# Turning values, keys and memory rows inside neighbouring stages, and attention alternating by head

## The chip, the cores and the metric

The kernel runs on one core of one Trainium2 chip. The metric is the device time of one execution in microseconds. Five engines work side by side and meet through semaphores: PE (TensorE: matrix products and transposes, which write PSUM), DVE (VectorE), ACT (ScalarE), POOL (GpSimd) and SP, which here only issues transfers.

## What is computed

One inference step of a decoder layer, in float32, for a prompt of 1,024 tokens and 64 sample tokens (1,088 columns in all). The change touches two pieces:

```
z = rmsnorm(x, g_mix) @ w_in ; aq, ak, av, ... = split(z)
for (window, dilation) in ((128,1), (512,4), (2048,16)):        # 8 heads of 64
    o, lse = softmax(aq @ ak.T / 8 - slope * distance) @ av     # three groups merged by their sums
win_k_prompt, win_v_prompt = ak, av  as rows (token, head * 64)
mem_k, mem_v = rmsnorm(mem) @ w_ck, rmsnorm(mem) @ w_cv         # 256 memory tokens, outputs too
q = rmsnorm(h) @ w_cq                                           # then attention over the memory
```

## The kernel before

Activations lie transposed: features on the 128 partitions, tokens along the free dimension. A projection gives one block of 128 output features at a time. For each of eight 128-row pieces of the weight block, `products` (line 250) issues three passes (high by high, low by high, high by low) over 384, 384 and 320 tokens, so 72 matmuls (line 257) to a block, or 24 for the memory's 256 tokens. SP loads the weights (`proj_load`, 194), DVE splits them in a high and a low part (`split_at`, 202) and scales each block out of PSUM (`take`, 213). Blocks alternate between two weight slots and two sets of three PSUM banks, 0 to 2 and 3 to 5. `proj_tensor` (291) runs blocks in pairs, the first pair written out if a hook stands before its pieces.

The order of the work is written out by hand, engine by engine, at the end of the file. Where stages share buffers, all engines wait for each other at a meeting (`Chain.meet`, 180: the engine drains, counts up `phase_done` and waits until four engines have).

**Keys and values.** Queries, then keys and values (one projection of 8 blocks, `akv`) are made. After a meeting, `kv_turn_tensor` (485) turns them into rows, 4 transposes per tile of 128 tokens, 9 tiles of keys and 9 of values, 72 transposes over four PSUM banks. ACT copies each tile out (`kv_turn_scalar`, 495), keys into a stage of four slots that wait for the stores before them, values into `vtok`, which attention reads. SP issues the bias table of the first head pair and then all stores (`kv_store`, 509). A second meeting follows.

**Attention.** 32 units, (head pair p, query block qb), go through a pipeline. PE, at step u: `scores` of unit u for both heads (565, banks 0 to 3), `values` of unit u-3 (589, banks 6 and 7), `turn` of unit u-2, which transposes the probabilities of head 0 and then head 1 (577, banks 4 and 5 in turn, up to four key tiles to a bank). DVE: `logits` of u (adds the bias table, finds the row's extreme, line 623), `scale` of u-1 by the reciprocal of its sum (632), and it copies the result of u-3 out (637). ACT: `exponentials` of u-1 for head 0 and head 1 (659), then `take` of u-2 for head 0 and head 1 (667), which frees banks 4 and 5. A unit has qb+1 key tiles, so the steps grow over eight units and then start again.

**Memory.** Keys and values of the memory are two projections of 8 blocks, `mk` and `mv2`. After a meeting `mkv_turn_tensor` (1754) makes 32 transposes in eight banks, ACT copies them out (1765), another meeting follows, and the projection `cq` begins with the sums of its norm (`sums_hooks`, 356, line 338).

Of the kernel before, what the change touches and what calls it, by code (L numbers as in the profile page):

```python
# [13 lines left out]
P = 128  # L14
D = 1024
KB = D // P
SEQ = 1024
# [67 lines left out]
def build(nc, A, O):  # L85
    with ExitStack() as ctx:
# [394 lines left out]
        k_stage = cut(WRT, 0, 4, AW)  # L481
        kv_turned, kv_taken = sem("kv_turned"), sem("kv_taken")
        k_stored = [sem(f"k_stored{i}") for i in range(4)]

        def kv_turn_tensor(pe):
            for g in range(2 * TT):
                t, which = g // 2, g % 2
                n = P if t < TT - 1 else NS
                if g >= 4:
                    pe.wait_ge(kv_taken, g - 3)  # L490
                for j in range(NP):
                    mm = nc.tensor.transpose(PS[0:n, g % 4, j * P:(j + 1) * P], akv[:, NP * which + j, t * P:t * P + n], IDENT[:, :])
                mm.then_inc(kv_turned, 1)

        def kv_turn_scalar(act):
            act.wait_ge(xt_stored, 16)
            for g in range(2 * TT):
                t, which = g // 2, g % 2
                n = P if t < TT - 1 else NS
                act.wait_ge(kv_turned, g + 1)  # L500
                if which == 0:
                    if t >= 4:
                        act.wait_ge(k_stored[t % 4], 16 * (t // 4))
                    out = k_stage[0:n, t % 4, :]
                else:
                    out = vtok[:, t, :] if t < TT - 1 else VNEW[:, :]
                nc.scalar.activation(out, PS[0:n, g % 4, :], ACT.Copy).then_inc(kv_taken, 1)

        def kv_store(sp):

            bias_load(sp, 0)
            wk, wv = (O[n][0].rearrange("(t p) h d -> p t (h d)", p=P) for n in ("win_k_p", "win_v_p"))
            for t in range(TT):
                sp.wait_ge(kv_taken, 2 * t + 1)
                if t < TT - 1:
                    sp.dma_start(wk[:, t, :], k_stage[:, t % 4, :]).then_inc(k_stored[t % 4], 16)
                    sp.wait_ge(kv_taken, 2 * t + 2)
                    stored(sp.dma_start(wv[:, t, :], vtok[:, t, :]))
                else:
                    sp.wait_ge(kv_taken, 2 * t + 2)  # L520
                    for b in range(DB):
                        rows = slice(b * DT, (b + 1) * DT)
                        sp.dma_start(O["win_k_s"][b, PAST:PAST + DT].rearrange("t h d -> t (h d)"),
                                     k_stage[rows, t % 4, :]).then_inc(k_stored[t % 4], 16)
                        stored(sp.dma_start(O["win_v_s"][b, PAST:PAST + DT].rearrange("t h d -> t (h d)"), VNEW[rows, :]))
            for i in range(4):
                sp.wait_ge(k_stored[i], 16 * (len(range(i, TT - 1, 4)) + (DB if i == (TT - 1) % 4 else 0)))
            mark["kv"] = stores[0]

        def q_wide_pool(pool):  # L530
            chains["pool"](nc.gpsimd.memset(QX[:, :, :, :], 0.0))
# [6 lines left out]
            chains["pool"](nc.gpsimd.tensor_copy(KNEW[:, :, :], ak[:, :, SEQ:N]))  # L538
# [25 lines left out]
        def att_tensor(pe):  # L564
            def scores(u):

                p, qb = UNITS[u]
                if u:
                    pe.wait_ge(logit_ready, 2 * u)
                for g, n in key_groups(u):  # L570
# [6 lines left out]
            def turn(u):  # L577
                for e in range(2):
                    pe.wait_ge(prob_scaled, 2 * u + e + 1)
# [2085 lines left out]
```

## Time and profile before

| what | value |
|---|---|
| median of 3 runs (lowest, highest) | 2062.66 us (2059.22, 2066.27) |
| the profiled execution's own time | 2058.03 us |
| its span, first to last instruction | 2056.2 us |
| PE busy, share of the span | 1940.2 us, 94% |
| DVE, ACT, POOL busy | 939.7, 424.2, 70.6 us |
| chain that ended last, by engine | PE 87%, DVE 5%, ACT 3%, DMA 2% |
| mean granted clock of TensorE | 0.974 |

The time is 1.8 us more than the span. A timeline row gives start, duration, engine, line, operation, output<-input, count, and in brackets how long the engine was idle before it and who ended that. Several like instructions in a row are merged into one with their count. The granted clock is a share of the full 2.4 GHz, so 0.50 is the lower level of 1.2 GHz.

### The profile page before, as it was taken

To read this page: it belongs to the slowest core of one execution; us is meant where nothing else is said; L and a number is where in the kernel's file an instruction comes from. 1 tells how busy PE (TensorE), PEld (TensorE's weight loads), DVE (VectorE), ACT (ScalarE), POOL (GpSimd) and SP (SyncE) were. 2 spreads that over 40 slices of the span, in tenths; PEclk is the share of its full clock that TensorE was granted. 3 is DMA by queue.
4 is the path that set the end of the run, shared out by engine and by line. 5 is a ranking of instruction groups with operands and counts; after the bars stand their busy time and mean duration, and the time that the engine had idled before them with its cause. 6 is when DMAs were issued, how large, how long until landed. Compare 5 with 4: busy or idle time off the path is not lost.

```text
span 2056.2 us, 30359 instructions
## 1 busy us (share of the span) xinstructions
PE 1940.2 (94%) x13210; PEld 1834.1 (89%) x13210; DVE 939.7 (46%) x1619; ACT 424.2 (21%) x804; POOL 70.6 (3%) x79
## 2 busy tenths in 40 slices
PE   8998887999897889989999999999999999999997
PEld 7996657999886569989977999999999999999997
DVE  6223673566376357781244235433333333333354
ACT  5004672011221351211043112010010001000026
POOL 0000003000011300300000000000000000000000
PEclk9999999999987999999999999999999999999998
DMA  6105801111164972153054111111111111112112
GB/s 227 52 20 210 287 1 46 51 41 33 61 227 171 411 293 64 50 143 93 31 205 144 31 41 42 48 34 52 41 51 33 45 52 45 36 39 59 36 36 87
DMA packets 165622, 188.56 MB, mean 92 GB/s; under 512 B 15663, under 2 KB 153423, under 8 KB 160794
## 3 DMA queue, kind: packets, MB, share of 16 engines
q1 hardware_dynamic: 164282, 157.89, 23.4%
q10 hardware_dynamic: 1248, 29.36, 3.7%
q8 instruction: 67, 1.10, 0.2%
q14 instruction: 25, 0.20, 0.0%
HBM read 170.46 MB, written 50.33 MB: 107 GB/s over the span
## 4 chain that ended last, share of the span: by engine, by line
PE 87%; DVE 5%; ACT 3%; DMA 2%; issue 1%; SPq 0%; DVEq 0%; ACTq 0%
PE psum L257 65%; PE psum L268 2%; PE psum L2254 2%; PE psum L573 2%; PE psum L1389 1%; PE psum L1854 1%; PE psum L1875 1%; PE psum L597 1%; PE psum L1093 1%; PE psum L585 1%; PE psum L277 1%; PE psum L1404 1%; ACT wide L667 1%; PE psum L1083 1%; DVE weights_lo L210 1%
## 5 line engine op out<-in xcount | busy, mean ns | idle before, releaser
L257 PE MATMUL psum<-x_lo,weights_hi 128*128 128x384 f32 (+1 forms) x2208 | 488.2, 329 | 0.0
L257 PE MATMUL psum<-x_hi,weights_hi 128*128 128x384 f32 (+1 forms) x2016 | 446.8, 329 | 8.6 <-DVE weights_lo L210 4.8
L257 PE MATMUL psum<-x_hi,weights_lo 128*128 128x384 f32 (+1 forms) x2016 | 445.5, 329 | 0.0
L208 DVE CAST weights_hi<-weights_raw 128x1024 fp32r<-128x1024 f32 (+1 forms) x138 | 92.3, 669 | 700.9 <-PE psum L257 678.8
L257 PEld LDWEIGHTS psum<-x_lo,weights_hi 128*128 128x128 f32 x2208 | 378.5, 188 | 0.0
L257 PEld LDWEIGHTS psum<-x_hi,weights_hi 128*128 128x128 f32 x2016 | 345.4, 188 | 9.5 <-issue 5.4
L257 PEld LDWEIGHTS psum<-x_hi,weights_lo 128*128 128x128 f32 x2016 | 345.7, 188 | 0.0
L210 DVE TENSOR_TENSOR weights_lo<-weights_raw,weights_hi 128x1024 fp32r<-128x1024 f32 (+1 forms) x138 | 162.1, 1174 | 4.7
L2170 ACT ACTIVATE scratch<-scratch 128x1088 f32<-128x1088 f32 x22 | 24.5, 1116 | 418.7 <-DVE scratch L2184 418.7
L257 PE MATMUL psum<-hidden_hi,weights_hi 128*128 128x384 f32 (+1 forms) x432 | 95.2, 328 | 0.0
L257 PE MATMUL psum<-hidden_lo,weights_hi 128*128 128x384 f32 (+1 forms) x432 | 95.2, 328 | 0.0
L257 PE MATMUL psum<-hidden_hi,weights_lo 128*128 128x384 f32 (+1 forms) x432 | 95.2, 328 | 0.0
L2172 ACT ACTIVATE hidden_hi<-scratch 128x1088 fp32r<-128x1088 f32 x22 | 24.5, 1113 | 260.3 <-DVE scratch L2195 260.3
L257 PEld LDWEIGHTS psum<-hidden_hi,weights_lo 128*128 128x128 f32 x432 | 73.8, 188 | 0.0
L257 PEld LDWEIGHTS psum<-hidden_lo,weights_hi 128*128 128x128 f32 x432 | 73.8, 188 | 0.0
L257 PEld LDWEIGHTS psum<-hidden_hi,weights_hi 128*128 128x128 f32 x432 | 73.8, 188 | 0.0
L242 DVE TENSOR_TENSOR residual_T<-psum,residual_T 128x384 f32<-128x384 f32 (+1 forms) x96 | 45.2, 528 | 24.4 <-PE psum L257 24.4
L219 DVE TENSOR_TENSOR wide<-psum,scratch 128x384 f32<-128x384 f32 (+1 forms) x72 | 33.9, 527 | 38.5 <-PE psum L257 38.4
L667 ACT ACTIVATE wide<-psum 128x512 f32<-128x512 f32 (+3 forms) x96 | 42.0, 488 | 42.6 <-PE psum L585 42.6
L573 PE MATMUL psum<-wide 64*128 64x512 f32 (+3 forms) x192 | 42.7, 551 | 7.1 <-DVE small L623 4.6
L597 PEld LDWEIGHTS psum<-wide 128*64 128x64 f32 x576 | 30.9, 137 | 18.5 <-ACT wide L667 9.9
L257 PE MATMUL psum<-cross_hi,weights_hi 128*128 128x384 f32 (+1 forms) x192 | 42.4, 329 | 2.9 <-DVEq L183 2.9
(362 smaller groups left out, 2427.5 us busy)
## 6 DMA issues: line engine op xcount, KB each, us to landing
weights_raw<-in_w_in_dram SPq DMA_DIRECT2D x28, 512.0 KB, 3.7
work<-in_cache_win_k_dram SPq DMA_DIRECT2D x6, 2048.0 KB, 12.4
weights_raw<-in_w_gate_dram SPq DMA_DIRECT2D x22, 512.0 KB, 3.7
weights_raw<-in_w_up_dram SPq DMA_DIRECT2D x22, 512.0 KB, 3.7
work<-in_cache_win_v_dram ACTq DMA_DIRECT2D x5, 2048.0 KB, 11.3
weights_raw<-in_w_down_dram SPq DMA_DIRECT2D x24, 384.0 KB, 3.2
weights_work<-in_cache_mem_k_dram SPq DMA_DIRECT2D x8, 1024.0 KB, 4.9
work<-in_cache_mem_v_dram SPq DMA_DIRECT2D x8, 1024.0 KB, 8.5
```

Source lines behind the costliest of these rows:

```text
L208: nc.vector.tensor_copy(whi[:, w, 0:nk, :], raw[:, w, 0:nk, :]).then_inc(w_high, 1)
L210: nc.vector.tensor_tensor(wlo[:, w, 0:nk, :], raw[:, w, 0:nk, :], whi[:, w, 0:nk, :].bitcast(F32), ALU.subtract)\
L219: last = nc.vector.tensor_tensor(out, src, r, ALU.mult)
L242: last = nc.vector.tensor_tensor(out, PS[:, 3 * ((n0 + j) % 2) + c, 0:w], out, ALU.add)
L257: mm = nc.tensor.matmul(PS[:, 3 * s + c, 0:n], w[:, slot, k0 + k], x[part][:, k0 + k, t0:t0 + n], start=(k == 0 and w is whi and part == 0 ...
L268: nc.tensor.matmul(PS[:, 3 * s + c, 0:n], w[:, slot, k0 + k], x[0][:, k0 + k, t0:t0 + n], start=(k == 0 and w is whi), stop=False)
L573: mm = nc.tensor.matmul(PS[:, 2 * e + g, 0:n * P], aq[rows, p, qb * P:(qb + 1) * P], ak[rows, p, 512 * g:512 * g + n * P], start=True, sto ...
L597: mm = nc.tensor.matmul(PS[HD * e:HD * e + HD, 6 + u % 2, 0:P], vtok[:, j, (2 * p + e) * HD:(2 * p + e + 1) * HD], prob_T[:, u % 2, e, j * ...
L667: nc.scalar.activation(prob_T[:, u % 2, e, 512 * g:512 * g + n * P], PS[:, 4 + i % 2, 0:n * P], ACT.Copy)\
L2170: nc.scalar.activation(silu_g[:, q % 2], silu_g[:, q % 2], ACT.Silu).then_inc(silu_done, 1)
L2172: nc.scalar.activation(ghi[:, i], silu_g[:, q % 2], ACT.Copy).then_inc(h_high, 1)
L2254: mm = nc.tensor.matmul(PS[:, i % 4, 0:w], wk[:, k], x[:, k, t0:t0 + w], start=(k == 0 and a == 0), stop=(k == LK - 1 and a == 2))
```

## The change

Values are projected before keys (two projections of 4 blocks). The 36 transposes of the values stand ahead of the pieces of the keys' second block, in banks 6 and 7. The 36 of the keys stand in the first three steps of attention, three tiles to a step, after that step's scores; ACT copies them out before its exponentials. The keys' stage has nine slots, so nothing waits for a store before it; the first four lie where the second bias table is to land, and the result of the second head pair waits for their stores. The two meetings are gone; the first bias table is issued when the last block of keys is complete.

In attention, PE does half of `values`, `turn` of head 0, the other half, `turn` of head 1. ACT does exponential and copy of head 0, then of head 1.

For the memory, the 16 transposes of `mk` go into the second block of `mv2` and the 16 of `mv2` into the second block of `cq`, four to a group, and both meetings are gone.

```diff
+        def v_turn_hook(pe):
+            def before(k):
+                if k == 0:
+                    pe.wait_ge(z_taken, NB["akv"] + NP)
+                    pe.wait_ge(rnorm_ready, J["x"][1] + 1)
+                for t in ((k,) if k < KB - 1 else (k, k + 1)):
+                    if t >= 2:
+                        pe.wait_ge(av_taken, t - 1)
+                    kv_turn(av, t).then_inc(av_turned, 1)
+            return before
...
+        def k_turn_tensor(pe, tiles):
+            for t in tiles:
+                if t >= 2:
+                    pe.wait_ge(ak_taken, t - 1)
+                elif t == 0:
+                    pe.wait_ge(av_taken, TT)
+                    pe.wait_ge(z_taken, NB["akv"] + 2 * NP)
+                kv_turn(ak, t).then_inc(ak_turned, 1)
...
         def kv_store(sp):
+            sp.wait_ge(z_ready, NB["akv"] + 2 * NP)
             bias_load(sp, 0)
...
             for u in range(len(UNITS) + 3):
                 if u < len(UNITS):
                     scores(u)
-                if u >= 3:
-                    values(u - 3)
-                if 2 <= u < len(UNITS) + 2:
-                    turn(u - 2)
+                if u < 3:
+                    k_turn_tensor(pe, range(3 * u, 3 * u + 3))
+                elif u == 3:
+                    pe.wait_ge(ak_taken, TT)
+                for e in range(2):
+                    if u >= 3:
+                        values(u - 3, e)
+                    if 2 <= u < len(UNITS) + 2:
+                        turn(u - 2, e)
...
             for u in range(len(UNITS) + 2):
-                if 1 <= u <= len(UNITS):
-                    exponentials(u - 1, 0)
-                    exponentials(u - 1, 1)
-                if u >= 2:
-                    take(u - 2, 0)
-                    take(u - 2, 1)
+                if u < 3:
+                    k_turn_scalar(act, range(3 * u, 3 * u + 3))
+                for e in range(2):
+                    if 1 <= u <= len(UNITS):
+                        exponentials(u - 1, e)
+                    if u >= 2:
+                        take(u - 2, e)
...
+        def mk_turn_hook(pe):
+            def before(k):
+                if k == 0:
+                    pe.wait_ge(z_taken, NB["mk"] + KB)
+                if k % 2 == 0:
+                    mkv_turn(pe, k // 2)
+            return before
+        def mv_turn_hook(pe):
+            def before(k):
+                if k == 2:
+                    pe.wait_ge(z_taken, NB["mv2"] + KB)
+                    pe.wait_ge(rnorm_ready, J["cross"][1] + 1)
+                if 2 <= k < 6:
+                    mkv_turn(pe, k + 2)
+            return before
...
-            proj_tensor(pe, (xhi, xlo), 8, NB["akv"])
-            c.meet()
-            kv_turn_tensor(pe)
-            c.meet()
+            proj_tensor(pe, (xhi, xlo), 4, NB["akv"])
+            proj_tensor(pe, (xhi, xlo), 4, NB["akv"] + NP, before_first=lambda k: None, before_second=v_turn_hook(pe))
...
-            proj_tensor(pe, (mhi, mlo), 8, NB["mv2"], MCH)
-            c.meet()
-            mkv_turn_tensor(pe)
-            c.meet()
-            proj_tensor(pe, (xhi, xlo), 8, NB["cq"], before_first=sums_hooks(pe, nacc, sq_summed, J["cross"][0] + KB, 2, 0, 2, J["cross"][2]))
+            proj_tensor(pe, (mhi, mlo), 8, NB["mv2"], MCH, before_first=lambda k: None, before_second=mk_turn_hook(pe))
+            pe.wait_ge(mkv_taken, 4)
+            proj_tensor(pe, (xhi, xlo), 8, NB["cq"], before_first=sums_hooks(pe, nacc, sq_summed, J["cross"][0] + KB, 2, 0, 2, J["cross"][2]),
+                        before_second=mv_turn_hook(pe))
```

On PE at the end of the keys' projection and the start of attention the order was, with the semaphores that each waits for in brackets (line 492 turns keys and values, line 573 makes scores, line 585 turns probabilities):

```order
L492 MATMUL psum<-ident,wide 64x128 [waits kv_taken]
L492 MATMUL psum<-ident,wide 64x128 x3
L573 MATMUL psum<-wide 128x128 [waits phase_done]
L573 MATMUL psum<-wide 128x128
L573 MATMUL psum<-wide 128x256 [waits logit_ready]
L573 MATMUL psum<-wide 128x256
L573 MATMUL psum<-wide 128x384 [waits logit_ready]
L573 MATMUL psum<-wide 128x384
L585 MATMUL psum<-ident,scratch 128x128 [waits prob_scaled]
L585 MATMUL psum<-ident,spare 128x128 [waits prob_scaled]
```

and it is now (line 593 makes scores, line 490 turns):

```order
L593 MATMUL psum<-wide 128x128 [waits z_taken]
L593 MATMUL psum<-wide 128x128
L490 MATMUL psum<-ident,wide 128x128 [waits z_taken,av_taken]
L490 MATMUL psum<-ident,wide 128x128 x7
L490 MATMUL psum<-ident,wide 128x128 [waits ak_taken]
L490 MATMUL psum<-ident,wide 128x128 x3
L593 MATMUL psum<-wide 128x256 [waits logit_ready]
L593 MATMUL psum<-wide 128x256
L490 MATMUL psum<-ident,wide 128x128 [waits ak_taken]
L490 MATMUL psum<-ident,wide 128x128 x3
```

The first scores no longer stand behind the meeting, and the keys' transposes stand between the first three scores, each tile from the third on waiting for ACT's copy.

On ACT, where the unit with eight key tiles has its exponentials (line 659) and the unit before it is copied out (line 667), the order was:

```order
L659 ACTIVATE scratch,small<-scratch,small 128x1024 [waits logit_ready] x2
L667 ACTIVATE wide<-psum 128x512 [waits pt_ready,o_ready]
L667 ACTIVATE wide<-psum 128x384 [waits pt_ready]
L667 ACTIVATE wide<-psum 128x512 [waits pt_ready]
L667 ACTIVATE wide<-psum 128x384 [waits pt_ready]
```

and it is now (lines 689 and 697):

```order
L689 ACTIVATE scratch,small<-scratch,small 128x1024 [waits logit_ready]
L697 ACTIVATE wide<-psum 128x512 [waits pt_ready,o_ready]
L697 ACTIVATE wide<-psum 128x384 [waits pt_ready]
L689 ACTIVATE scratch,small<-scratch,small 128x1024 [waits logit_ready]
L697 ACTIVATE wide<-psum 128x512 [waits pt_ready]
L697 ACTIVATE wide<-psum 128x384 [waits pt_ready]
```

The second exponential moved behind the first head's copies and ahead of the second head's.

On PE in the second block of `mv2` (line 1792 turns the memory's keys) it now stands so:

```order
L1792 MATMUL psum<-ident,wide 128x128 [waits z_taken,w_split]
L1792 MATMUL psum<-ident,wide 128x128 x3
L257 MATMUL psum<-mem_hi,weights_hi 128x256
L257 MATMUL psum<-mem_lo,weights_hi 128x256
L257 MATMUL psum<-mem_hi,weights_lo 128x256
L257 MATMUL psum<-mem_hi,weights_hi 128x256
L257 MATMUL psum<-mem_lo,weights_hi 128x256
L257 MATMUL psum<-mem_hi,weights_lo 128x256
L1792 MATMUL psum<-ident,wide 128x128 x4
```

Before, all 32 stood behind the last block of `mv2`, between two meetings.

## Rows read from the trace of the kernel before

**Rows 1.** The page's head and its first part (busy time by engine).
```profile
span 2056.2 us, 30359 instructions
...
PE 1940.2 (94%) x13210; PEld 1834.1 (89%) x13210; DVE 939.7 (46%) x1619; ACT 424.2 (21%) x804; POOL 70.6 (3%) x79
```
**Rows 2.** The chain of waits: start, duration, what (the first three projections).
```profile
48.46 120.00 PE psum L257 x720
```
**Rows 3.** Timeline from 165 to 200 us, all engines.
```profile
168.48 1.42 DVE L219 TENSOR_TENSOR wide<-psum,scratch 128x384 f32<-128x384 f32 x3 [10.57 <-PE psum L257]
169.98 0.37 SPq L553 DMA_DIRECT2D weights_work<-in_prompt_bias_dram  x1
...
170.00 5.51 PE L492 MATMUL psum<-ident,wide 128*128 128x128 f32 x48 [1.56 <-DVEq L183]
...
171.28 0.59 ACT L507 ACTIVATE wide<-psum 128x512 f32<-128x512 f32 x1
...
182.63 0.49 PE L573 MATMUL psum<-wide 64*128 64x128 f32 x4 [2.01 <-ACTq L183]
...
188.44 2.08 PE L573 MATMUL psum<-wide 64*128 64x512 f32 x4 [0.53 <-DVE small L623]
...
196.27 1.56 PE L573 MATMUL psum<-wide 64*128 64x512 f32 x8 [0.29 <-DVE small L623]
```
**Rows 4.** The bias table's transfer issued at 170.0 us, from issue to landing.
```profile
DMA to landing us min/median/max: 5.5/5.5/5.5
```
**Rows 5.** Stretches: length, busy time (count) of PE, PEld, DVE, ACT, POOL; clock, DMA share, GB/s.
```profile
172.00:176.00 4.00, 3.51 (x32) 3.19 (x30) 0.00 (x0) 2.80 (x6) 0.69 (x3) 1.00 1.03 402
187.00:190.00 3.00, 2.47 (x8) 0.80 (x6) 1.89 (x8) 1.68 (x6) 0.00 (x0) 0.50 0.26 48
921.00:923.00 2.00, 0.99 (x5) 0.99 (x6) 0.91 (x1) 0.00 (x0) 0.00 (x0) 0.61 0.00 0
```
**Rows 6.** Waits in 220 to 252.5 us, one head pair: total us, times, longest.
```profile
PE psum L585 <- ACT wide L667: 1.8, 3, 0.7
PE psum L585 <- DVE spare L632: 0.8, 1, 0.8
PE psum L573 <- DVE small L623: 0.7, 2, 0.5
PE psum L597 <- ACT wide L667: 0.3, 1, 0.3
```
**Rows 7.** PE's timeline in the same head pair, around its widest unit.
```profile
236.82 1.99 PE L573 MATMUL psum<-wide 64*128 64x512 f32 x8
238.73 1.31 PE L597 MATMUL psum<-wide 128*64 128x128 f32 x20
239.98 0.88 PE L585 MATMUL psum<-ident,scratch 128*128 128x128 f32 x6
241.47 0.85 PE L585 MATMUL psum<-ident,scratch 128*128 128x128 f32 x6 [0.62 <-ACT wide L667]
242.25 0.49 PE L573 MATMUL psum<-wide 64*128 64x128 f32 x4
```
**Rows 8.** ACT's and DVE's timelines there.
```profile
240.73 0.87 ACT L667 ACTIVATE wide<-psum 128x512 f32<-128x512 f32 x2 [1.11 <-PE psum L585]
...
242.90 1.15 ACT L659 ACTIVATE scratch<-scratch,small 128x1024 f32<-128x1024 f32 x1
```
**Rows 9.** PE's and DVE's timelines at the end of the memory's projections.
```profile
917.97 0.28 PE L257 MATMUL psum<-mem_hi,weights_lo 128*128 128x256 f32 x1
922.01 5.09 PE L1758 MATMUL psum<-ident,wide 128*128 128x128 f32 x32 [3.75 <-DVEq L183]
928.03 1.98 PE L338 MATMUL psum<-scratch,ones 128*128 128x512 f32 x4 [0.93 <-ACTq L183]
...
912.60 0.69 DVE L208 CAST weights_hi<-weights_raw 128x1024 fp32r<-128x1024 f32 x1 [0.41 <-PE psum L257]
...
917.92 0.42 DVE L219 TENSOR_TENSOR wide<-psum,wide 128x256 f32<-128x256 f32 x1
```

More of the change, by code:

```diff
@@ L495, in kv_turn_scalar @@
[L495 to L498, printed above, removed]
-                n = P if t < TT - 1 else NS
[L500 to L507, printed above, removed]
+        k_stage = [cut(WRT, AW * t, AW) for t in range(4)] + [cut(HB, 1792 + AW * t, AW) for t in range(TT - 4)]
@@ new lines, in build, with kv_turn @@
+        av_turned, av_taken, ak_turned, ak_taken = (sem(n) for n in ("av_turned", "av_taken", "ak_turned", "ak_taken"))
+        k_stored = [sem(f"k_stored{i}") for i in range(2)]
+        K_STORES = [len(range(i, TT - 1, 2)) + (DB if i == (TT - 1) % 2 else 0) for i in range(2)]
+        def kv_turn(src, t):
+            n = P if t < TT - 1 else NS
+            for j in range(NP):
+                mm = nc.tensor.transpose(PS[0:n, 6 + t % 2, j * P:(j + 1) * P], src[:, j, t * P:t * P + n], IDENT[:, :])
+            return mm
@@ new lines, in v_turn_hook, with v_turn_scalar @@
+        def v_turn_hook(pe):
[8 more added lines that the diff above has]
+            return before
+        def v_turn_scalar(act):
+            act.wait_ge(xt_stored, 16)
+            for t in range(TT):
+                n = P if t < TT - 1 else NS
+                act.wait_ge(av_turned, t + 1)
+                nc.scalar.activation(vtok[:, t, :] if t < TT - 1 else VNEW[:, :], PS[0:n, 6 + t % 2, :], ACT.Copy).then_inc(av_taken, 1)
@@ new lines, in k_turn_tensor, with k_turn_scalar @@
+        def k_turn_tensor(pe, tiles):
[6 more added lines that the diff above has]
+                kv_turn(ak, t).then_inc(ak_turned, 1)
+        def k_turn_scalar(act, tiles):
+            for t in tiles:
+                n = P if t < TT - 1 else NS
+                act.wait_ge(ak_turned, t + 1)
+                nc.scalar.activation(k_stage[t][0:n], PS[0:n, 6 + t % 2, :], ACT.Copy).then_inc(ak_taken, 1)
@@ L526, in kv_store @@
-            for i in range(4):
-                sp.wait_ge(k_stored[i], 16 * (len(range(i, TT - 1, 4)) + (DB if i == (TT - 1) % 4 else 0)))
+            sp.wait_ge(av_taken, TT)
+            for t in range(TT - 1):
+                stored(sp.dma_start(wv[:, t, :], vtok[:, t, :]))
+                sp.wait_ge(ak_taken, t + 1)
+                sp.dma_start(wk[:, t, :], k_stage[t]).then_inc(k_stored[t % 2], 16)
+            sp.wait_ge(ak_taken, TT)
+            for b in range(DB):
+                rows = slice(b * DT, (b + 1) * DT)
+                sp.dma_start(O["win_k_s"][b, PAST:PAST + DT].rearrange("t h d -> t (h d)"),
+                             k_stage[TT - 1][rows]).then_inc(k_stored[(TT - 1) % 2], 16)
+                stored(sp.dma_start(O["win_v_s"][b, PAST:PAST + DT].rearrange("t h d -> t (h d)"), VNEW[rows, :]))
@@ L528, in kv_store @@
+            for i in range(2):
+                sp.wait_ge(k_stored[i], 16 * K_STORES[i])
             mark["kv"] = stores[0]
         def q_wide_pool(pool):
+            pool.wait_ge(z_taken, NB["akv"] + 2 * NP)
             chains["pool"](nc.gpsimd.memset(QX[:, :, :, :], 0.0))
@@ L2208, in build @@
         y_turned, y_taken, f_gain, y_scaled = sem("y_turned"), sem("y_taken"), sem("final_gain"), sem("y_scaled")
-        y_stored = [(k_stored[i], 16 * len(range(i, TT - 1, 4)) + (16 * DB if i == (TT - 1) % 4 else 0)) for i in range(2)]
+        y_stored = [(k_stored[i], 16 * K_STORES[i]) for i in range(2)]
         def last_split(dve, j):
@@ L2477, in _ @@
             token_norms_scalar(act)
[L2478 to L2480 removed]
+            v_turn_scalar(act)
             att_scalar(act)
```

128 lines of the change are left out of this document (55 added, 73 removed).

## Prediction

> **What bounds the kernel now.** I read the page first: the span is 2056.2 us and PE is busy for 94% of it [rows 1], so only stretches in which PE stands still, or does work twice as slowly as it could, have anything to give. The diff points at three places, and I read each by PE's timeline and then by who ended PE's waits. (1) The projections end at 48.46 + 120.00 = 168.46 us [rows 2], and the first scores come at 182.63 [rows 3]: between them lie a meeting, 72 transposes and another meeting. (2) Attention: in 32.5 us, about one head pair, PE waits 1.8 + 0.8 us before transposes of the second head, 0.3 before values and 0.7 before scores [rows 6]. I count the 0.8 with ACT's, though DVE is named: the turn needs a bank that ACT empties only after two exponentials. (3) The memory's last product starts at 917.97, the sums of `cq` at 928.03 [rows 9]. Elsewhere the change moves nothing that PE waits for.
>
> **Price of a transpose.** Back to back 48 take 5.51 us, 0.115 us each [rows 3], at the full clock (172 to 176 us [rows 5]); just after PE stood still, 5 take 0.99, 0.2 each, at a clock of 0.61 (921 to 923 us [rows 5]). One set among products keeps the dense price, since its loads queue like any other's: I take 0.115. The Trainium skill (TensorE: Matmul & The Clock Gate, Part 4: PE-mode transpose) says that the full rate does not engage in transpose mode. The trace differs: 32 transposes, with nothing else on PE, ran in 172 to 176 us at a clock of 1.00. By that page each would cost about 0.2, a rival below.
>
> **The start of attention.** Before, unit 5's scores stand at 196.27, 27.8 us after the projections' end [rows 2, 3]; by then either order has settled. Now:
> - The values' 36 transposes lengthen PE's tenth block by 36 x 0.115 = 4.1 us. ACT copies a tile in 0.59 [rows 3], a tile comes every 1.96 us (nine products of 0.167 and four transposes), so PE does not wait. DVE and SP are ahead there.
> - Count T from the new end of the projections. DVE's last block takes 1.42 [rows 3], so keys are whole at T = 1.5. The bias table, hidden until now behind the transposes, is issued at T = 0 and lands 5.5 later [rows 4]; DVE's first logits wait for it, and with them everything on DVE. This is the wait that replaces the meetings. Under it PE turns keys' tiles 0 to 2 (T = 1.5 to 4.1) and waits.
> - First logits done at 6.0. Now I price PE at the half clock, which is what the trace shows for a thinly used start (0.50 in 187 to 190 us [rows 5]): scores at 0.52 a key tile (unit 3's four took 2.08 [rows 3]), a tile's four transposes at 0.8. Scores of unit 1 to 7.0, three tiles to 9.4, unit 2's scores to 11.0, three tiles to 13.4, two short turns to 14. Unit 3's scores stand at T = 14; before, at 188.44, 20.0 after the end.
> - ACT is now late: it copies nine tiles at 0.6 and then owes four exponentials and copies, until T = 16.9; values of unit 0 wait for that. From unit 4 (17.4) the clock is full, as it was before from about the same distance; unit 5's scores come at T = 20.6.
> - So 27.8 becomes 4.1 + 20.6 = 24.7: **-3.1 us**. Bounds: at the full clock these six tiles give back 24 x 0.085 = 2.0 and the two scores half of their 2.6, together -6.4; with the clock low for two units longer (a score step of 2.08 would else be about half) and a table some 3 us later through the stores queued behind it, +2. I take the middle one, as it is priced from the same stage.
> - The second table waits for the keys' stores, whose last ones can be issued only when ACT has copied the ninth tile, by the working above some 18 us after the old end. It is needed 20 us later and the first took 5.5: covered; without that cover it would cost its 5.5.
>
> **Attention by head.** I replay the widest unit, T = 0 where PE starts its scores (236.82 [rows 7]). Before: scores to 1.9, values 1.25, turn of head 0 to about 4.0, wait of 0.62 for the bank, turn of head 1 from 4.65, next scores at 5.43. Now: scores to 1.9; two of five key tiles of the values to 2.4; turn of head 0 to 3.2; its bank is copied by 3.75 (a copy of four tiles is 0.6 [rows 3]); the rest of the values to 3.9; turn of head 1 starts unhindered and ends at 4.7: next scores 0.7 earlier. But ACT, done with head 0 at 4.0, runs head 1's exponential, 1.15 [rows 8], before it may copy head 1 (0.87): free at 6.0. The next unit has one key tile, its scores end at 5.2, and its values wait 0.8 for that copy where they waited 0.3. So part is given back. Step by step through the eight units in the same manner the lead is 0.85 us two units on, stays near 0.7 through the middle units, where scores wait for DVE's logits as before, and is 1.3 a period later: 4 x 1.3 = **-5.2 us**. Bounds: all of ACT's waits gone, 4 x (1.8 + 0.8 + 0.3) = -11.6; the other end is that the late exponential delays DVE (below). PE's work itself is the same: halves of values are the same matmuls.
>
> **The memory.** From the last product's end, 917.97 + 0.28, to the sums at 928.03 are 9.8 us. Products can follow at once: the splits are done, and the last take that the bank needs ends at 918.34 [rows 9]: 9.7 us go. Added are 32 x 0.115 = 3.7: 16 in the second block of `cq`, where PE is the bound, count in full; 16 in `mv2`, where DVE sets the pace and waited only 0.41 for PE [rows 9], count in full as well, because a later block makes DVE as late. ACT's copies find it idle, and its norm is ready before the second block. 9.7 - 3.7 = **-6.0 us**. Bounds: `mv2`'s half hidden after all, -7.8; each of four groups kept waiting for a copy of 0.6, -3.6. The stores of the memory's rows are issued later now, behind six loads of `cq`; POOL waits for them after `cq`, some 40 us later: covered.
>
> **Sum.** -3.1 - 5.2 - 6.0 = -14.3 us. The profiled execution took 2058.0, so 2043.7; the median of the runs shown is 4.6 above it, which I keep: 2062.7 - 14.3 = 2048.4, say **2048.5**.
>
> **Rivals.**
> - *More than forecast.* The start at the full clock and all of ACT's waits gone: -6.4 - 11.6 - 7.8 = -25.8, 2037; halfway from the forecast, 2043. For it: PE, DVE and ACT all have idle time in attention. Against: the give-back above. Chance 0.12.
> - *ACT's strict order eats attention's part, and the table the start's.* Only the memory's 6.0 is left: 2056.7. For it: ACT waits for PE before each head's copies (1.11 at the widest unit [rows 8]), and that wait now stands before an exponential. Chance 0.13.
> - *Slower.* The same exponential goes late enough that DVE waits for it before it scales, and DVE's next logits, which stand behind that, hold PE's next scores. In a wide unit the chain is scores 1.9, half of the values 0.5, turn 0.8, copy 0.8, exponential 1.15, scale 0.85: 6.0, and the next logits are wanted when the next scores end, 4.7 + 1.9 = 6.6. It decides where this margin of 0.6 is lost. If the four wide units of each head pair overshoot by 1.5, attention loses 16 x 1.5 = 24 instead of gaining 5.2: 2062.7 + 24 - 9.1 = 2077.6. Chance 0.06.
> - *Transposes among products at half clock.* 36 + 32 at 0.2 instead of 0.115 cost 5.8 more: 2054.3. This is the rule named above, which the rows speak against. Chance 0.03.
> - *The forecast*, 2043 to 2055: 0.66.
>
> **How the numbers follow.** 0.3%, 6.2 us, is about what a measurement of this kernel can tell from no change: faster is below 2056.5. Forecast, the first and the fourth rival lie there (0.81) and a little of the second; most of the second is within it, 0.11; slower 0.06 for the third and a little for a mishap at the start: 0.82, 0.11, 0.07. The range holds the forecast's bounds, half of the first rival and most of the second: 2041 to 2058.
>
> **What would show it.** Right: no gap of over 2 us on PE between the projections and the first scores, then DVE's first logits ended by the table some 6 us after the last product; PE's waits on ACT before line 604's transposes (585 before) mostly gone, and a larger wait of values (line 618) on ACT's copy at one-tile units; sums of `cq` within 0.5 us of the last memory product. Wrong: DVE's scale waiting for ACT in each wide unit; a head pair of 32.5 us or more; transposes among products at 0.2 us; a table that lands later than 7 us.

## The result, and the profile after

The changed kernel takes 2052.9 us (median of 13 runs, 2046.9 to 2055.7), the kernel before 2063.3 beside it (13 runs): the ratio is 0.9938, 95% interval 0.9925 to 0.9951, that is 10 to 15.5 us less (the two medians differ by 10.5). The forecast difference of 14.3 us lies within this; the time is 4.4 us above the forecast 2048.5 and inside the range of 2041 to 2058. Inside, the terms are not what the sum had. The page's head and first part, after (before: [rows 1]):

```profile
span 2050.4 us, 30328 instructions
...
PE 1951.4 (95%) x13210; PEld 1840.9 (90%) x13210; DVE 940.7 (46%) x1619; ACT 424.3 (21%) x804; POOL 70.7 (3%) x79
```

The span fell by only 5.8 us in this profile, and PE, with the same 13210 instructions, is busy 11.2 us longer. Where the change reaches, the stages became 15 us shorter; this profile gives 9 back elsewhere: 2.6 before the projections' first product (51.08 us, before 48.46), 4.9 between the gates and 760 us (last experiments), and the rest in small pieces.

In the changed file line 490 turns keys and values, 593 makes scores, 604 turns probabilities, 618 makes values; DVE has its logits on 650 and its scaling from 657; ACT has its exponentials on 689 and its copies of turned probabilities on 697. In the variants some of these stand a line later.

**Start of attention.** The chain of waits, after (start, duration, what):

```profile
51.08 83.99 PE psum L257 x504
135.51 1.49 PE psum L257 x9
137.43 1.49 PE psum L257 x9
...
149.49 25.51 PE psum L257 x153
...
317.67 13.81 PE psum L257 x72
...
911.42 6.02 PE psum L257 x48
917.65 1.96 PE psum L338 x4
```

The projections take 175.00 - 51.08 = 123.92 us instead of 120.00 [rows 2]: the values' transposes cost 3.9. Nine products and a tile's four transposes come every 1.92 us (137.43 - 135.51), nine products alone take 1.50: 0.11 for each transpose. Then PE's timeline:

```profile
174.92 0.49 PE L593 MATMUL psum<-wide 64*128 64x128 f32 x4
176.59 1.06 PE L490 MATMUL psum<-ident,wide 128*128 128x128 f32 x8 [1.18 <-DVE wide L219]
...
180.90 0.79 PE L593 MATMUL psum<-wide 64*128 64x256 f32 x4 [2.34 <-DVE small L650]
181.63 2.92 PE L490 MATMUL psum<-ident,wide 128*128 128x128 f32 x12
...
187.58 1.13 PE L593 MATMUL psum<-wide 64*128 64x512 f32 x4
...
194.09 1.56 PE L593 MATMUL psum<-wide 64*128 64x512 f32 x8
```

and DVE's first logits:

```profile
180.34 0.29 DVE L650 CUSTOM_DVE_ANT_0 scratch<-psum,weights_work 128x128 f32<-128x128 f32 x1 [3.90 <-DMA weights_work<-in_prompt_bias_dram]
```

The meetings are gone and the bias table stands in their place: DVE waits 3.90 us for it, PE 2.34 for DVE. Unit 5's scores start 19.1 us after the last product, where they stood at 27.8 [rows 2, 3]. With the 3.9 that is -4.8. Three stretches of the start (from and to, length, busy and count of PE, PEld, DVE, ACT, POOL; clock, DMA share, GB/s):

```profile
180.00:184.00 4.00, 3.10 (x15) 2.44 (x16) 1.29 (x8) 0.97 (x2) 0.00 (x0) 0.67 1.05 406
184.00:187.00 3.00, 2.75 (x17) 1.64 (x16) 1.34 (x7) 2.43 (x8) 0.00 (x0) 0.87 1.02 379
187.00:190.00 3.00, 2.25 (x16) 1.11 (x14) 1.67 (x7) 2.77 (x11) 0.00 (x0) 1.00 1.03 383
```

The clock is at half for 3.4 us of the first two stretches (2 x (0.33 x 4 + 0.13 x 3)) and full from 187; the prediction had priced everything from the table on at half.

**Attention.** Waits from 220 to 251.5 us, one head pair (total, times, longest; before: [rows 6]):

```profile
PE psum L618 <- ACT wide L697: 1.0, 2, 0.5
PE psum L593 <- DVE small L650: 0.3, 1, 0.3
DVE small L657 <- ACT scratch L689: 2.1, 2, 1.7
DVE small L657 <- ACT spare L689: 1.6, 1, 1.6
DVE small L657 <- ACT weights_work L689: 0.6, 1, 0.6
```

No transpose waits for ACT any more, the values do instead, and DVE's waits on exponentials grew from 0.9 to 4.3 us; they cost PE little. They come at the widest unit and at the second head of the two narrow units behind it, not in each wide unit. From unit 5's scores to the end of the last values the time fell from 123.3 to 119.8.

**Memory.** The sums of `cq` start 0.2 us after the memory's last product (917.44, 917.65) instead of 9.8 [rows 9]. From the start of the sums to its last product `cq` grew by 1.7 (98.2 to 99.9), its 16 transposes at 0.11 each; `mk` and `mv2` together, from first to last product, grew by 0.9 (52.8 to 53.7; by 0.6 to 1.8 over all the profiles with and without), less than the 1.8 that 16 transposes take. From the first product of `mk` to the last of `cq` it is 153.8 us instead of 160.9: -7.0.

### The profile page after: what moved, and what is told of

Same layout as the page of the kernel before. It is cut to its first block, busy times and chain, and to the rows that moved or that the text cites. A ratio compares the mean times of both kernels' runs of the same rounds, so it can differ in the third digit from the quotient of the medians.

```text
span 2050.4 us, 30328 instructions
## 1 busy us (share of the span) xinstructions
PE 1951.4 (95%) x13210; PEld 1840.9 (90%) x13210; DVE 940.7 (46%) x1619; ACT 424.3 (21%) x804; POOL 70.7 (3%) x79
## 4 chain that ended last, share of the span: by engine, by line
PE 88%; DVE 4%; ACT 3%; DMA 2%; issue 1%; SPq 0%; DVEq 0%; ACTq 0%
PE psum L257 65%; PE psum L268 2%; PE psum L2307 2%; PE psum L593 2%; PE psum L618 1%; PE psum L1907 1%; PE psum L1420 1%; PE psum L604 1%; PE psum L1928 1%; PE psum L1124 1%; PE psum L1114 1%; PE psum L277 1%; PE psum L1435 1%; ACT wide L697 1%; PE psum L1941 1%
## 5 line engine op out<-in xcount | busy, mean ns | idle before, releaser
L618 PEld LDWEIGHTS psum<-wide 128*64 128x64 f32 x576 | 30.2, 136 | 22.0 <-issue 11.2
L618 PE MATMUL psum<-wide 128*64 128x128 f32 x576 | 44.5, 283 | 5.8 <-ACT wide L697 5.8
```

The costliest lines, as they stand in the source:

```text
L618: mm = nc.tensor.matmul(PS[HD * e:HD * e + HD, 6 + u % 2, 0:P], vtok[:, j, (2 * p + e) * HD:(2 * p + e + 1) * HD], prob_T[:, u % 2, e, j * ...
```

## The experiments

Each ran beside the kernel before on the same chip. Two measures of the trace leave out what happens elsewhere: the **period**, from the first scores of one head pair to those of the next, once settled (it repeats within 0.03 us in each of these kernels' profiles), and the **gate**, from the projections' last product to the first product of the gates behind attention. In the expectations below, the distances of 142 to 148 us to that product are counted from the projections' last product, though the words say from their first.

| kernel | median us | ratio to before, 95% | first pair | period | gate | at the same clock |
|---|---|---|---|---|---|---|
| changed | 2052.9 | 0.9938 (0.9925-0.9951) | 32.2 | 31.49 | 142.7 | 0 |
| changed, again | 2053.9 | 0.9949 (0.9930-0.9968) | 31.0 | 31.50 | 141.5 | -0.2 |
| memory undone | 2058.5 | 0.9973 (0.9955-0.9992) | 33.6 | 31.49 | 144.1 | +4.6 |
| values and keys undone | 2054.0 | 0.9955 (0.9937-0.9973) | | 31.50 | | +2.8 |
| attention order undone | 2048.7 | 0.9925 (0.9899-0.9951) | 34.2 | 32.16 | 146.8 | +2.3 |
| the same, again | 2051.3 | 0.9946 (0.9925-0.9967) | 31.7 | 32.15 | 144.3 | +1.4 |
| ScalarE's order undone | 2044.2 | 0.9912 (0.9885-0.9939) | 30.9 | 31.21 | 140.2 | -1.3 |
| the same, again | 2045.5 | 0.9930 (0.9908-0.9953) | 30.9 | 31.21 | 140.3 | -1.3 |
| TensorE's order undone | 2054.5 | 0.9957 (0.9943-0.9972) | 32.0 | 33.45 | 149.4 | +6.9 |
| copies early at narrow steps | 2048.1 | 0.9930 (0.9910-0.9950) | 33.6 | 31.16 | 143.1 | -0.6 |
| bias table early | 2045.0 | 0.9893 (0.9869-0.9918) | 28.6 | 31.50 | 139.1 | -2.6 |
| table early, ScalarE's order undone | 2045.8 | 0.9924 (0.9901-0.9946) | 28.5 | 31.21 | 137.8 | -5.3 |

"First pair" is the same distance as the period for the first head pair, in which the start lies. The last column is an estimate of the whole time against the changed kernel's, with the scatter of the clock taken out; it is explained at the end of this section.

**Memory undone.**

```diff
-            proj_tensor(pe, (mhi, mlo), 8, NB["mv2"], MCH, before_first=lambda k: None, before_second=mk_turn_hook(pe))
-            pe.wait_ge(mkv_taken, 4)
+            proj_tensor(pe, (mhi, mlo), 8, NB["mv2"], MCH)
+            c.meet()
+            mkv_turn_tensor(pe)
+            c.meet()
```

> The change with the memory's part undone: its 32 transposes again between two meetings. If the parts add up: about 6.7 us slower than the changed kernel, so some 6 us faster than before; 9.8 us from the last memory product to the sums of the next projection. Rival, that what the memory gained is given back in later stages: less than 3 us slower than the changed kernel.

The parts of DVE and ACT and the place of the stores go back with it. The ratio is 0.0024 to 0.0035 above the changed kernel's, 5 to 7 us. The block with its two meetings is back, 11.4 us from the last product's end (912.48) to the sums:

```profile
916.38 6.67 PE L1789 MATMUL psum<-ident,wide 128*128 128x128 f32 x32 [3.91 <-DVEq L183]
923.83 1.98 PE L338 MATMUL psum<-scratch,ones 128*128 128x512 f32 x4 [0.77 <-ACTq L183]
```

That is 1.6 more than the 9.8 expected: its 32 transposes took 6.67 us, most of them at a granted clock of 0.50 (916 to 920 us), where the kernel before took 5.09 [rows 9]. The sign and the size of the memory's term hold.

**Values and keys undone.**

```diff
-            proj_tensor(pe, (xhi, xlo), 4, NB["akv"])
-            proj_tensor(pe, (xhi, xlo), 4, NB["akv"] + NP, before_first=lambda k: None, before_second=v_turn_hook(pe))
+            proj_tensor(pe, (xhi, xlo), 8, NB["akv"])
+            c.meet()
+            kv_turn_tensor(pe)
+            c.meet()
```

> The kernel before with only the order by head and the memory's part: keys and values are turned between two meetings. If the parts add up: 4 to 5 us slower than the changed kernel, so some 8 us faster than before; unit 5's scores 27.8 us after the projections' end. Rival, that the first bias table's wait eats what the two meetings gave: within 1.5 us of the changed kernel.

This one was built from the kernel before, with the other two parts put in. From the first product of the projections to unit 5's scores it takes 147.6 us, as before (147.8); with the change 143.0, 141.8 and 144.4 (the two profiles of the changed kernel, and that with the memory undone). So the join gives 3 to 6 us, by the clock of the start; the ratio, 1 to 4 us higher, points the same way, though alone it would not exclude the rival's 1.5.

**Attention's order undone, twice.**

```diff
-                for e in range(2):
-                    if u >= 3:
-                        values(u - 3, e)
-                    if 2 <= u < len(UNITS) + 2:
-                        turn(u - 2, e)
+                if u >= 3:
+                    values(u - 3, 0)
+                    values(u - 3, 1)
+                if 2 <= u < len(UNITS) + 2:
+                    turn(u - 2, 0)
+                    turn(u - 2, 1)
...
-                for e in range(2):
-                    if 1 <= u <= len(UNITS):
-                        exponentials(u - 1, e)
-                    if u >= 2:
-                        take(u - 2, e)
+                if 1 <= u <= len(UNITS):
+                    exponentials(u - 1, 0)
+                    exponentials(u - 1, 1)
+                if u >= 2:
+                    take(u - 2, 0)
+                    take(u - 2, 1)
```

> The change with attention's order by head undone on PE and ACT (values whole, both turns, both exponentials, both copies); keys, values and memory stay as changed. If the parts add up: a head pair back from 31.5 to 32.4 us, PE's waits for ACT before the second head's turns back at about 2.6 us a pair, and 3 to 5 us slower than the changed kernel, so some 8 to 10 us (0.4 to 0.5%) faster than before. Rival, that the order by head only moves the waits: the same time as the changed kernel within 1 us.

> The changed kernel with the attention's old order on TensorE and ScalarE, once more, beside the changed kernel on the same chip. By its first profile the alternation is worth 4.2 us up to the first gate product (146.8 against 142.7 us from the projections' first product). Theory: nothing takes this back, and the whole is 3 to 5 us slower than the changed kernel, its first result (2048.7 of six runs, below the changed kernel) having been scatter. Rival: the gain is given back behind the attention; then the two agree within 1.5 us although the 4.2 us are there at the first gate product.

Neither run is slower than the changed kernel, though the period is 0.66 us longer. From unit 5's scores to the last values it takes 122.7 us both times, against 119.8: the alternation is worth 2.9 us there, not 5.2. Two ratios whose intervals are 4 to 5 us to either side can't show that, nor refute it. Behind attention, from the gates to 760 us, the old order's two profiles were 3.5 and 4.7 us shorter than the changed kernel's two, which would take the gain back; but the five profiles with the new order on both engines span 437.9 to 452.9 us there, and at the same clock the old order is the slower one by 2.3 and 1.4 us. So the loss behind attention goes with the clock; that the order has no part in that clock is not shown. Of the two halves of the edit:

**ScalarE's order undone, twice; TensorE's order undone.** Each is one half of the diff above.

> Only ScalarE's order undone (both exponentials, then both heads' copies); TensorE still alternates values and turn. Theory A, ScalarE's order pays: without it the second head's turn waits for copies behind two exponentials, the waits of the turns on ScalarE come back at about 1 us a pair of heads, and the first gate product comes 3 to 5 us later than in the changed kernel (146 to 148 us from the projections' first product). Theory B, TensorE's order pays, because the values between the two turns cover ScalarE's copies: 0 to 1.5 us later (143 to 144).

> The kernel with only ScalarE's order undone, once more. Its stages are 1.3 to 2.4 us shorter than the changed kernel's up to the first gate product, but its six runs were 9.7 us below. Theory: the rest was the clock in the turns behind the attention (half there in the changed kernel's profiles of both chips, full in this one's), so a second sample of runs has a median 2 to 8 us below the changed kernel (2045 to 2051, ratio 0.991 to 0.994). Rival: the order itself sets the clock there; then it is 2044 again, with the four transposes at 0.44 us again.

> Only TensorE's order undone (values of both heads, then both turns); ScalarE still alternates exponential and copy. Theory A, ScalarE's order pays: 0 to 1.5 us later at the first gate product than in the changed kernel (143 to 144 us from the projections' first product), with the turns' waits on ScalarE small. Theory B, TensorE's order pays: 3 to 5 us later (146 to 148), the waits of the second head's turns back. If the two need each other, both of these runs are 3 us or more later.

The halves differ in sign. One period in each of four kernels (columns as in the three stretches of the start), and PE's and DVE's waits (total, times, longest). Both orders old (the second run):

```profile
203.96:236.11 32.15, 28.61 (x266) 19.32 (x265) 22.85 (x73) 22.52 (x57) 0.00 (x0) 1.00 0.93 327
```

```profile
PE psum L604 <- ACT wide L698: 2.3, 4, 0.7
PE psum L593 <- DVE small L651: 0.7, 2, 0.5
PE psum L618 <- ACT wide L698: 0.3, 1, 0.3
```

Both new, the changed kernel:

```profile
207.09:238.58 31.49, 30.05 (x265) 19.19 (x264) 23.02 (x73) 22.27 (x57) 0.00 (x0) 1.00 0.97 334
```

TensorE's alone new (ScalarE's undone):

```profile
204.04:235.25 31.21, 30.09 (x266) 19.18 (x265) 22.92 (x73) 22.86 (x57) 0.00 (x0) 1.00 0.97 339
```

```profile
PE psum L618 <- ACT wide L697: 0.3, 1, 0.3
PE psum L593 <- DVE small L650: 0.3, 1, 0.3
PE psum L604 <- ACT wide L697: 0.2, 1, 0.2
```

ScalarE's alone new (TensorE's undone):

```profile
204.81:238.26 33.45, 28.60 (x265) 19.32 (x265) 23.01 (x72) 22.12 (x57) 0.00 (x0) 1.00 0.90 315
```

and its waits from 204 to 239 us, a period and 1.5 us more:

```profile
DVE small L658 <- ACT weights_work L690: 3.4, 3, 2.6
DVE small L658 <- ACT scratch L690: 3.2, 3, 2.3
PE psum L604 <- ACT wide L698: 2.9, 5, 0.7
DVE small L658 <- ACT spare L690: 2.5, 3, 1.5
PE psum L618 <- ACT wide L698: 1.4, 2, 0.7
PE psum L593 <- DVE small L651: 1.1, 2, 0.8
```

PE's idle time in a period is 32.15 - 28.61 = 3.54 us with both old, 1.44 with both new, 1.12 with TensorE's alone, 4.85 with ScalarE's alone. So theory B holds in kind: TensorE's order takes the waits away (those of line 604 from 2.3 us to 0.2), as the second half of the values now stands between the two turns while ACT copies. Its numbers missed on both sides: without ScalarE's order the gate came 1.3 to 2.4 us earlier, not 0 to 1.5 later, and without TensorE's 6.7 to 7.9 later, not 3 to 5. ScalarE's order has nothing left to gain and makes exponentials late: DVE's waits on them are 9.1 us in the 35 us shown with ScalarE's order alone (3.4 + 3.2 + 2.5), 4.3 a period in the changed kernel. In all ScalarE's alternation costs 0.28 us a pair with TensorE's order, and 1.3 without it. And TensorE's alternation has a price: for the same matmuls PE is busy 1.44 us longer a period, 30.05 against 28.61 (30.09 and 28.60 in the two kernels with one order), whichever order ScalarE has. That is about 0.1 for each of the 15 more changes between values and transposes in eight units (two in each step, but one where the unit's values have a single key tile and are not split). The widest unit shows it, after (before, [rows 7], the step is 5.43 us with 0.62 of waiting in it):

```profile
233.66 1.99 PE L593 MATMUL psum<-wide 64*128 64x512 f32 x8
235.58 0.66 PE L618 MATMUL psum<-wide 128*64 128x128 f32 x8
236.16 0.88 PE L604 MATMUL psum<-ident,scratch 128*128 128x128 f32 x6
236.97 0.88 PE L618 MATMUL psum<-wide 128*64 128x128 f32 x12
237.78 0.88 PE L604 MATMUL psum<-ident,scratch 128*128 128x128 f32 x6
238.58 0.49 PE L593 MATMUL psum<-wide 64*128 64x128 f32 x4
239.62 0.88 PE L618 MATMUL psum<-wide 128*64 128x128 f32 x12 [0.55 <-ACT wide L697]
```

The values take 0.58 + 0.81 = 1.39 us from start to start, in one piece 1.25 (239.98 - 238.73 [rows 7]); the step takes 4.92 with no wait, before 4.81 without its wait. By these starts a change costs 0.06 to 0.07 us. Why it costs this no run shows.

**Copies early at the narrow steps.**

```diff
-                for e in range(2):
-                    if 1 <= u <= len(UNITS):
-                        exponentials(u - 1, e)
-                    if u >= 2:
-                        take(u - 2, e)
+                narrow = u < len(UNITS) and UNITS[u][1] in (0, 1)
+                steps = [(exponentials, 0), (take, 0), (take, 1), (exponentials, 1)] if narrow else [
+                    (exponentials, 0), (take, 0), (exponentials, 1), (take, 1)]
```

> ScalarE copies both heads ahead of the second exponential at the steps that issue a one-tile or a two-tile unit's scores, and alternates elsewhere. Theory: what ScalarE's alternation costs (31.49 us a pair against 31.21 with its order undone) is the copy that the values of the one- and two-tile steps wait for, 0.55 and 0.44 us a pair; with those copies early both waits go and the period is 30.5 to 31.2. Rival: the second head's exponential, now behind two copies, is late for DVE's scaling and the next turn; then the period is 31.4 or more, with DVE's waits on exponentials grown from 11 us.

The period falls to 31.16, as without ScalarE's alternation: its cost sits in the copies that the values of the narrow steps wait for. Not all of that wait goes (0.6 of 1.0 us a pair stays), and DVE's scalings, now late by up to 3.3 us, add no wait of PE for scores (0.3 us as before).

**The bias table early; and with ScalarE's order undone.** The table trades places with the keys' stage, and is fetched when the last weights are split.

```diff
-        bias_tab = tuple(cut(WRT, 2048 * (1 - i), 2, SEQ) for i in range(2))
+        bias_tab = tuple(cut(WRT, 2048 * i, 2, SEQ) for i in range(2))
-        k_stage = [cut(WRT, AW * t, AW) for t in range(4)] + [cut(HB, 1792 + AW * t, AW) for t in range(TT - 4)]
+        k_stage = [cut(WRT, 2048 + AW * t, AW) for t in range(4)] + [cut(HB, 1792 + AW * t, AW) for t in range(TT - 4)]
...
-            sp.wait_ge(z_ready, NB["akv"] + 2 * NP)
+            sp.wait_ge(w_split, NB["akv"] + 2 * NP)
             bias_load(sp, 0)
```

> The changed kernel with the two bias tables' places exchanged, so that the first lands where the raw weights were and is issued when the last weights are split, some 20 us earlier; the keys' stage moves to the other place. If the table's landing is what attention's start waits for: DVE's wait of 3.9 us is gone, unit 5's scores come 3 to 4 us earlier after the projections' end, and the kernel is 3 to 4 us faster than the changed one. Rival, that ACT's nine copies of keys bound the start: under 1.5 us faster.

> Two edits of the runs before put together: the first bias table is fetched when the last projection weights are split, and ScalarE does both exponentials ahead of both heads' copies, while TensorE alternates. If the two gains are independent: the scores of the second pair of heads start 28.6 us (+- 0.5) after those of the first, as with the early table, the period from pair to pair is 31.21 us, from the second pair's first scores to the last values 105.6 us, and the first gate product comes 136 us (+- 1) after the projections' last product (changed kernel 141.5 to 142.7). The whole: 2 to 7 us below the kernel with the order of ScalarE alone undone only if the clock behind the attention is the same; ratio to the kernel before 0.987 to 0.991. Rival: with the table early, DVE's and ScalarE's start decides, and the second edit gives nothing at the start: 137 to 139 us to the first gate product.

DVE's first logits now follow the last product's take at once:

```profile
173.24 1.42 DVE L219 TENSOR_TENSOR wide<-psum,scratch 128x384 f32<-128x384 f32 x3 [10.57 <-PE psum L257]
174.58 0.28 DVE L650 CUSTOM_DVE_ANT_0 scratch<-psum,weights_work 128x128 f32<-128x128 f32 x1
```

Unit 5's scores in the changed kernel's second profile, where the last product ends at 172.6 us, and with the table early, where it ends at 173.2 us:

```profile
190.53 1.56 PE L593 MATMUL psum<-wide 64*128 64x512 f32 x8
```

```profile
188.75 1.56 PE L593 MATMUL psum<-wide 64*128 64x512 f32 x8
```

That is 15.5 us after the last product instead of 17.9, and the first pair takes 28.6 us instead of 31.0. The clock was at 1.00 throughout the start in both, so the table's wait was worth 2.4 us: less than the 3 to 4 expected, more than the rival's 1.5. The 3.6 us to the changed kernel's first profile hold its half clock too. The ratio, some 9 us below the changed kernel's, shows the sign, but not that size. With both edits the stages come out as in the runs with one: the first pair 28.5 us, the period 31.21, and 105.6 us from the second pair's first scores to the last values. The gate of 137.8 us is these put together with the 3.8 us behind the last values; the 136 expected doesn't follow from the same terms. 137.8 also lies where the rival put it, but what the rival meant is true of the start alone: ScalarE's order changes the first pair by 0.1 to 0.2 us, and the whole gain of the second edit comes in the later pairs. The ratio missed: by whole times it is no better than either alone.

**The changed kernel again.**

> The changed kernel once more, on the chip of the next three runs. The question is the 4.4 us that its first profile lost at half clock in the turns behind the attention (four transposes 0.85 us there, 0.44 in the kernel before). Theory: scatter of the clock, since the kernel with only the memory undone issues the same instructions up to there and ran those turns in 0.44; then a second profile has them at 0.44 as often as not, and the ratio to the kernel before is 0.9938 +- 0.0015 again. Rival: the new attention order shifts them into a stretch of half clock; then they are 0.85 again. From the first product of the projections to the first gate product: 142.7 us +- 0.5 by both.

The gate repeats within 1.2 us (0.5 was expected), but the turns were at half clock again. PE there, in the first profile of the changed kernel:

```profile
534.96 1.09 PE L991 MATMUL psum<-ident,wide 128*128 128x128 f32 x8 [2.77 <-ACTq L183]
...
537.25 2.18 PE L1006 MATMUL psum<-ident,scratch 128*128 128x128 f32 x9 [0.77 <-DVE work L982]
```

and with the memory undone, the same instructions up to there:

```profile
534.84 1.09 PE L991 MATMUL psum<-ident,wide 128*128 128x128 f32 x8 [2.77 <-ACTq L183]
...
537.13 1.20 PE L1006 MATMUL psum<-ident,scratch 128*128 128x128 f32 x9 [0.76 <-DVE work L982]
```

Two executions 0.12 us apart part here: the nine transposes take 2.18 us in one and 1.20 in the other. Of 13 profiles five ran these turns at half clock (the changed kernel twice, the attention's order undone once, the table early in both runs), and the time from the gates' first product to the products of line 268 near 760 us was then 443 to 453 us; in the other eight, the kernel before among them, it was 437 to 443. The order of attention alone does not decide it: order undone had one of each, and so had the changed kernel's own instructions up to there, at half twice and at full with the memory undone. With ScalarE's order undone the second run's median of 2045.5 us lies within the theory's 2045 to 2051, and the turns ran at full clock again, as the rival had it; but with the table early too they ran at half, so that order does not set the clock either. What selects the clock stays open.

**At the same clock.** Each execution has its mean granted clock on record. Over 166 executions of these kernels and of the kernel before, compared within each kernel, 0.001 less of mean clock goes with 1.5 us more of time. A line with this slope through each kernel's executions leaves a scatter of 1.6 us (one standard deviation), where the times of one kernel spread by up to 17. The last column of the table is the distance of a kernel's line from that of the changed kernel's first executions: an estimate from these times and clocks, good to about 1.5 us either way. It has every sign that the stages have, and about their size except for the memory (4.6 against 7.0): undoing TensorE's order costs the most, ScalarE's order is a small loss, the early table gives 2.6, and with both it is 5.3. The kernel before stands 8.4 to 9.4 us above the changed one. That is less than the stages' 15 us, and part of the difference is clock: the old start ran 10 us at half clock, the new one 3.4, and the old memory's transposes 3, which makes some 5 us (an estimate: half of the time at half clock). What the column can't say is whether an edit moves the clock itself.

## Why the prediction was right, and where its terms were not

- **Total.** -14.3 forecast, -10 to -15.5 measured; by stages -4.8, -2.9 and -7.0, together -14.7. The mechanisms are those of the prediction, but that the sum is so near is partly luck: two terms were too small by 1.7 and 1.0, one too large by 2.3, and the start's depends on a clock that differs from execution to execution.
- **Price of a transpose.** 0.115 was right: 0.11 among the keys' products, and 1.7 / 16 = 0.11 in `cq`. The rival by the Trainium skill (TensorE: Matmul & The Clock Gate, Part 4: PE-mode transpose), half rate in transpose mode, fell: the values' 36 would have cost about 7.2 us, not the 3.9 that the trace shows. The kernel before shows it too, where PE did nothing but the memory's transposes from 922.0 on and the clock rose to full among them (columns as in the stretches of the start):

```profile
923.00:925.00 2.00, 2.00 (x12) 2.00 (x11) 0.00 (x0) 1.33 (x3) 0.00 (x0) 0.53 0.00 0
925.00:927.00 2.00, 2.00 (x20) 1.85 (x17) 0.00 (x0) 2.00 (x5) 0.00 (x0) 1.00 0.00 0
```

- **Start, -3.1 forecast, -4.8 measured.** The table ended DVE's wait as predicted (landing 5.2 us after its issue, 5.5 forecast), and PE's only gap of over 2 us is the 2.34 that comes from it. The step that failed is "Now I price PE at the half clock": it was at half for 3.4 us only, and unit 3's scores stood 12.6 us after the end instead of 14, unit 5's 19.1 instead of 20.6. In the changed kernel's second profile the clock was full there and the gain was 147.8 - 141.8 = 6.0, by the bound of -6.4 at full clock; with the memory undone it was at half for 6.8 us, unit 5's scores came at 20.5 as priced, and the gain was 147.8 - 144.4 = 3.4. Of the nine profiles in which the table is waited for, five had the full clock throughout the start. So the working holds, and its clock was one of several that executions get.
- **Attention, -5.2 forecast, -2.9 measured.** The waits moved as replayed: those before line 604 vanished, that of the values at the one-tile unit was 0.55 (0.8 forecast). The step that failed is "PE's work itself is the same: halves of values are the same matmuls": the same matmuls, but 1.44 us more of busy time a pair, which eats most of the 2.1 us of idle time saved. The lead of 1.3 a period was 0.66. Against the profile of before alone the stage lost 3.5: there one settled period took 32.42 us, 0.27 more than its other and than both settled ones of each run with the order undone, and the last pair took 0.3 more.
- **The slower rival** named the mechanism that the runs then showed by itself: exponentials late for DVE, PE waiting for its logits. With TensorE's order in place its margin held; with ScalarE's order alone attention took 4.9 us more than with both orders old.
- **Memory, -6.0 forecast, -7.0 measured.** `cq`'s half cost 1.7 (1.85 forecast), `mv2`'s 0.9 instead of 1.85: part of it was hidden, where the prediction counted it in full "because a later block makes DVE as late". That is within the bounds.

## What to carry to other kernels

A wait that another engine ends can be covered by splitting PE's own work around it, but each switch between kinds of matmul has its price, here 0.06 to 0.1 us; subtract it before counting the gain. Judge two engines' orders apart: of this pair one gained 0.95 us a period, the other cost 0.28 and had cost 1.3 alone. When a meeting goes, look for what it hid (here a table's 5.5 us) and start that earlier. Where the clock scatters, compare periods of a stage, or whole times at the same clock.

The versions that take the rest are those with the table early or ScalarE's order undone: their medians lie at 2044 to 2046 us, below both kernels. The medians don't rank them; the gate (137.8 against 139.1 and 140.2) and the estimate at the same clock put the one with both first.

## What the runs showed of the hardware

- The clock granted at the same instructions differs from execution to execution: the start of attention had a first pair of 31.0, 32.2 and 33.6 us with the same program up to there, and the turns behind attention ran nine transposes in 1.20 or 2.18 us.
- Settled attention did not scatter at all: 31.49 to 31.51 us in each period of five profiles with the same order.
- With nothing but transposes on TensorE the granted clock stayed at 1.00 in one place (172 to 176 us before [rows 5]) and rose from 0.53 to 1.00 in another (923 to 927 us before).
- Splitting one run of 20 matmuls into 8 and 12 with transposes between cost 0.14 us from start to start.
